# Memory stored with its features on partitions, its squares summed by one VectorE reduction, its row totals taken one product group later

## The chip, the cores and the metric

The kernel runs on one core of a Trainium2 chip. Its time is the device time of one execution in microseconds (us). Before the change it is 976.28 us, the median of three runs (975.89 to 976.5). Inside a core, TensorE (PE in the profile, PEld for its weight loads) multiplies, VectorE (DVE) and ScalarE (ACT) work element by element, GpSimd (POOL) does the rest, and SyncE (SP) issues most transfers. All engines run their own instruction list in order and wait for one another through semaphores.

## The reference

One block of a hybrid encoder: 512 tokens of 1024 features pass an RMS norm and one wide projection, then three branches (a chunkwise mLSTM, a sparse attention that picks 128 keys per query, and a cross-attention into 256 memory tokens), each gated, merged and projected again. The change touches the start, where the memory's keys and values are made:

```python
def rms_norm(x, g):
    y = x32 * lax.rsqrt(jnp.mean(x32 * x32, axis=-1, keepdims=True) + EPS)
    return (y * g.astype(jnp.float32)).astype(x.dtype)
...
        mem_h = rms_norm(mem, mem_norm_g[l])          # mem: 256 tokens x 1024 features
        kv_m = mem_h @ w_mem_kv[l]                    # 1024 x 2048
        km = rms_norm(kv_m[..., :D_MEM].reshape(B, -1, MEM_HEADS, MEM_HD), mem_k_norm_g[l])
        vm = kv_m[..., D_MEM:].reshape(B, -1, MEM_HEADS, MEM_HD)
```

The memory's 1/sqrt factor belongs to a row of `mem`, so the kernel multiplies it in after the product (`kv_evac`); only the gain `mem_norm_g`, one number per feature, is multiplied in before.

## The kernel before

Every fp32 product is made of three single-pass products: an operand is split into a rounded high part and the rest, and high x high, low x high and high x low are added in PSUM. ScalarE writes the high parts (`w_hi`, `memT_hi`, `hT_hi`), VectorE subtracts them to get the low parts (`w_lo`, `memT_lo`, `hT_lo`). In the trace the memory's parts stand under the names `y_hi` and `y_lo`, whose space they use.

Weights come in panels of 1024 x 512, in halves `w_raw[:, 0]` and `w_raw[:, 1]`. The first two panels, of `w_mem_kv`, are cut into eight pieces (`PIECES`): pieces 0 to 3 are one k-tile (128 rows of weights) each, pieces 4 to 7 two k-tiles each. Each piece is loaded (`load_piece`), cast (`piece_high`, on ACT; piece 0 by DVE) and subtracted (`piece_low`, DVE). The next weights are the second half of panel 1 and panel 2, in quarters: `load_kv_half`, `half_high`, `half_low`.

At the start PE waits for the identity matrix, turns it 8 times (`warm`, results unused), and then turns the memory: `turn_tile(0..3)`, four 128x128 transposes each, through PSUM. `mem_high` (ACT) and `mem_low` (DVE) read these banks with the gain as scale, four operations per half tile. Between these stand the products `first_products(c, m, k0, k1)`: panel c, memory tile m, k-tiles k0 to k1; 96 products of 128x512 in all. After them comes `kv_panel(2, ...)`, whose first product waits for the seventh `w_first_lo`, the low part made by the first half of `half_low(0, 1, 2)`. Between its products PE turns the four tiles of `x` (`turn_tile(4..11)`), then one tile of small vectors (`vector_transposes`), and then makes the narrow product of 80 columns (L619, `hT` and `y` parts).

The memory's sums of squares are made by ACT (`square(0)`, `square(1)`, one accumulating pass over 1024 elements each, L1207). DVE turns a sum into mean plus epsilon (`variance`, L1822), POOL raises it to -0.5, and `kv_evac` on ACT multiplies by it.

DVE's list around there, in order: low parts of pieces 6 and 7 (L1865), four small operations on the rotary angles (L1900 to L1905), `half_low(1, 0, 1)` (two operations, L1878), `variance(0)`, `variance(1)`, seven more angle operations (L1910 to L1914), `variance(2)`, `variance(3)`, `half_low(0, 1, 2)`, and then the scaling of `x` (L1830) and its low parts (L1856).

Of the kernel before, what the change touches and what calls it, by code (L numbers as in the profile page):

```python
# [7 lines left out]
F32 = mybir.dt.float32  # L8
F32R = mybir.dt.float32r
I32 = mybir.dt.int32  # L10
ALU = mybir.AluOpType
# [3 lines left out]
P = 128  # L15
# [9 lines left out]
TURN_BANK = (0, 1, 0, 1, 2, 3, 0, 1, 2, 3, 0, 1)  # L25
# [3 lines left out]
FIRST_BANKS = ((0, 1), (2, 3))  # L29
WARM_TURNS = (8, 7)  # L30
# [111 lines left out]
def hybrid_block(nc, x, mem, positions, norm_g, mem_norm_g, w_in, conv_w, conv_b, mlstm_gate_b,  # L142
                 mlstm_norm_g, dsa_q_norm_g, dsa_k_norm_g, mem_q_norm_g, mem_k_norm_g,
                 w_mem_kv, w_branch, w_out, inv_freq, pos_cols, w_idx2, out):
    ctx = ExitStack()
    with ctx:
# [44 lines left out]
        mem_in = merged[:, 0:MT * D].rearrange("p (t n) -> p t n", t=MT)  # L191
        g_row = arena[:, 0:D]
        memg_rows = arena[0:KT, D:D + P]
        memg_col = cols[:, 0:KT]
# [3 lines left out]
        vec_rows = arena[0:92, 5 * D:5 * D + P]  # L198
# [130 lines left out]
        mem_landed = [sem(f"mem_landed{n}") for n in range(2 * MT)]  # L329
        g_landed, memg_landed = sem("g_landed"), sem("memg_landed")  # L330
        mem_hi = sem("mem_hi")
        half_turned, half_hi, half_lo = sem("half_turned"), sem("half_hi"), sem("half_lo")
# [52 lines left out]
        vec_cols = sem("vec_cols")  # L385
        memg_cols = sem("memg_cols")
# [9 lines left out]
        def turn_bank(n, k):  # L396

            return att[FIRST_BANKS[n][k // 2] if n < MT else TURN_BANK[n]]

        def half_tile(n):  # L400

            return (n % 2, n // 2) if n < 2 * MT else (n // 2, n % 2)

# [4 lines left out]
        wi, wkv, wo = w_in[0], w_mem_kv[0], w_out[0]  # L408
# [15 lines left out]
        def _(sp):  # L424
# [27 lines left out]
            def load_mem(n):  # L452
                m, half = half_tile(n)
                at = slice(half * 512, (half + 1) * 512)
                sp.dma_start(mem_in[:, m, at], mem[0, m * P:(m + 1) * P, at]).then_inc(mem_landed[n], 16)

            def load_piece(j, half, c0):
                kh, k0, k1 = PIECES[j]
                sp.dma_start(w_raw[:, kh, k0:k1, :], wkv[(half * KH + k0) * P:(half * KH + k1) * P, c0:c0 + 512]
                             .rearrange("(k p) n -> p k n", p=P))\  # L460
                    .then_inc(w_landed[kh] if j in LAST_PIECES else piece_landed[j], 16)
# [17 lines left out]
            load_kv_half(0, KV_PANEL[1], 512, 1)  # L479
            load_x(X_TILES[:2])  # L480
            load_kv_half(1, KV_PANEL[2], 2 * 512, 0)
            sp.dma_start(g_row, norm_g.partition_broadcast(P)).then_inc(g_landed, 16)
            load_x(X_TILES[2:3])
            load_kv_half(2, KV_PANEL[2], 2 * 512, 1)
            load_x(X_TILES[3:])
            with nc.allow_non_contiguous_dma(reason="a few columns of vectors"):
                sp.dma_start(idx2_raw, w_idx2).then_inc(idx2_landed, 16)
                sp.dma_start(vec_rows[0:64, :], conv_w[0].rearrange("j (b n) -> (j b) n", n=P)).then_inc(vec_landed, 16)
                sp.dma_start(vec_rows[64:80, :], conv_b[0].rearrange("(b n) -> b n", n=P)).then_inc(vec_landed, 16)
                sp.dma_start(vec_rows[80:88, :], mlstm_norm_g[0].rearrange("h (b n) -> (h b) n", n=P)).then_inc(vec_landed, 16)  # L490
                sp.dma_start(vec_rows[88:90, :], mem_q_norm_g[0].rearrange("(b n) -> b n", n=P)).then_inc(vec_landed, 16)
                sp.dma_start(vec_rows[90:92, :], mem_k_norm_g[0].rearrange("(b n) -> b n", n=P)).then_inc(vec_landed, 16)
# [4 lines left out]
            load(KV_PANEL[3], [(wkv, 3 * 512, 512)])  # L497
# [108 lines left out]
        def _(pe):  # L606
# [56 lines left out]
            def turn_tile(n):  # L663

                tile, half = half_tile(n)
                if n < 2 * MT:
                    pe.wait_ge(mem_landed[n], 16)
                else:
                    pe.wait_ge(x_scaled, tile - MT + 1)
                if n in (2, 3):  # L670
                    pe.wait_ge(xT_lo, n - 1)
                if n >= 6:
                    pe.wait_ge(xT_lo, n - 3)
                if n == 1:
                    pe.wait_ge(memg_cols, 2)
                for k in range(4):
                    if n < MT and k == 2:
                        ins.then_inc(half_turned, 1)
# [2006 lines left out]
```

## Time and profile before

| | |
|---|---|
| Median of three runs | 976.28 us |
| Lowest and highest | 975.89 and 976.5 us |
| Span of the profiled execution | 974.9 us |
| PE busy | 970.7 us |
| DVE, ACT, POOL busy | 649.9, 518.5, 246.0 us |
| DMA moved | 103.36 MB |

The page gives the span of the profiled execution, from its first to its last instruction, and no device time of its own; the span is 1.4 us under the median of the runs. Busy times are unions of an engine's instructions. A matmul's record is longer (0.39 us) than the step to the next one (about 0.23 us), since they overlap, so PE shows as busy even where it waits for a few tenths; the start times show such waits.

### The profile page before, as it was taken

The page shows a single profiled execution, that of the slowest core. Times are in us where ns is not written, and L with a number is a line of the kernel's source. Part 1 is how long each engine was busy: PE and PEld are TensorE (multiplying, and loading weights), DVE is VectorE, ACT ScalarE, POOL GpSimd, SP SyncE. Part 2 cuts the span into 40 slices and gives each one's busy share as a digit, 9 for nine tenths or more (in the row PEclk, how much of TensorE's full clock was granted, in tenths as well). Part 3 has the DMA queues.
Part 4 walks back from the last instruction along what each step waited for, and adds up shares of the span by engine and source line. Part 5 has one row for each costly group of instructions (what it writes and reads, how often), then busy time and mean ns, then how long its engine had stood idle before and what let it go on. Part 6 is the DMA issues. An engine that isn't in the chain of part 4 may idle for free.

```text
span 974.9 us, 13868 instructions
## 1 busy us (share of the span) xinstructions
PE 970.7 (100%) x4993; PEld 857.5 (88%) x4993; DVE 649.9 (67%) x1047; ACT 518.5 (53%) x790; POOL 246.0 (25%) x167
## 2 busy tenths in 40 slices
PE   9999999999999999999999999999999999999998
PEld 7888888898989989989898888898998989988887
DVE  6878987779565564653756443796776867735486
ACT  6977644445453453544447211776675857741351
POOL 0100822121011010010110800271622626106600
DMA  8624222112332322332322342707024050638412
GB/s 277 242 87 130 87 87 76 45 54 68 95 97 65 97 65 78 84 95 66 97 87 87 87 129 76 237 12 213 4 80 146 31 153 1 229 94 302 153 43 87
DMA packets 111622, 103.36 MB, mean 106 GB/s; under 512 B 4468, under 2 KB 95192, under 8 KB 111196
## 3 DMA queue, kind: packets, MB, share of 16 engines
q1 hardware_dynamic: 111564, 102.80, 33.5%
q8 instruction: 26, 0.43, 0.2%
q14 instruction: 16, 0.13, 0.0%
q10 hardware_dynamic: 16, 0.00, 0.0%
HBM read 98.59 MB, written 4.20 MB: 105 GB/s over the span
## 4 chain that ended last, share of the span: by engine, by line
PE 100%; POOL 0%; issue 0%; DVE 0%; POOLq 0%
PE proj L619 59%; PE proj L1064 9%; PE att L1091 7%; PE proj L1091 5%; PE att L1141 3%; PE proj L789 2%; PE att L946 2%; PE att L964 2%; PE att L886 1%; PE att L908 1%; PE proj L1021 1%; PE att L954 1%; PE att L935 1%; PE att L679 1%; PE att L1021 1%; PE proj L1141 1%
## 5 line engine op out<-in xcount | busy, mean ns | idle before, releaser
L1807 DVE TENSOR_TENSOR w_lo<-w_raw,w_hi 128x1536 fp32r<-128x1536 f32 (+1 forms) x58 | 124.0, 2138 | 134.8 <-ACT w_hi L1191 129.5
L1191 ACT ACTIVATE w_hi<-w_raw 128x1536 fp32r<-128x1536 f32 (+1 forms) x58 | 97.4, 1680 | 147.9 <-PE proj L619 147.7
L619 PE MATMUL proj<-hT_hi,w_hi 128*128 128x512 f32 x384 | 150.2, 391 | 0.0
L619 PE MATMUL proj<-hT_hi,w_lo 128*128 128x512 f32 x384 | 149.8, 390 | 0.0
L619 PE MATMUL proj<-hT_lo,w_hi 128*128 128x512 f32 x384 | 149.6, 390 | 0.0
L619 PE MATMUL proj<-w_hi,hT_hi 128*128 128x384 f32 (+1 forms) x280 | 96.7, 345 | 0.0
L619 PE MATMUL proj<-w_hi,hT_lo 128*128 128x384 f32 (+1 forms) x280 | 95.3, 340 | 0.0
L619 PE MATMUL proj<-w_lo,hT_hi 128*128 128x384 f32 (+1 forms) x280 | 95.1, 340 | 0.0
L619 PEld LDWEIGHTS proj<-hT_hi,w_lo 128*128 128x128 f32 x384 | 72.1, 188 | 15.2
L619 PEld LDWEIGHTS proj<-hT_lo,w_hi 128*128 128x128 f32 x384 | 72.1, 188 | 14.5
L619 PEld LDWEIGHTS proj<-hT_hi,w_hi 128*128 128x128 f32 x384 | 72.1, 188 | 14.5
L619 PE MATMUL proj<-y_hi,w_hi 128*128 128x512 f32 x192 | 75.4, 393 | 0.0
L619 PE MATMUL proj<-y_lo,w_hi 128*128 128x512 f32 x192 | 74.8, 389 | 0.0
L619 PE MATMUL proj<-y_hi,w_lo 128*128 128x512 f32 x192 | 74.7, 389 | 0.0
L2574 POOL TENSOR_TENSOR arena<-arena 128x1024 f32<-128x1024 f32 x8 | 15.2, 1896 | 229.9 <-ACT arena L1466 229.9
L619 PEld LDWEIGHTS proj<-w_hi,hT_hi 128*128 128x128 f32 x280 | 52.6, 188 | 1.4
L619 PEld LDWEIGHTS proj<-w_lo,hT_hi 128*128 128x128 f32 x280 | 52.6, 188 | 1.4
L619 PEld LDWEIGHTS proj<-w_hi,hT_lo 128*128 128x128 f32 x280 | 52.5, 188 | 1.0
L2299 DVE TENSOR_TENSOR w_lo<-w_raw,w_hi 128x1536 fp32r<-128x1536 f32 (+1 forms) x21 | 35.3, 1682 | 23.4 <-ACT w_hi L1593 23.4
L2605 POOL TENSOR_TENSOR w_raw<-merged,w_raw 128x384 f32<-128x384 f32 x32 | 41.9, 1351 | 29.8 <-DVE w_lo L2299 29.8
L1593 ACT ACTIVATE w_hi<-w_raw 128x1536 fp32r<-128x1536 f32 (+1 forms) x21 | 29.1, 1387 | 31.4 <-POOL w_raw L2605 12.9
L619 PEld LDWEIGHTS proj<-y_hi,w_lo 128*128 128x128 f32 x192 | 36.0, 188 | 7.5
(445 smaller groups left out, 2399.3 us busy)
## 6 DMA issues: line engine op xcount, KB each, us to landing
w_raw<-w_in_in SPq DMA_DIRECT2D x106, 256.0 KB, 3.2
w_raw<-w_in_in SPq DMA_DIRECT2D x32, 512.0 KB, 4.4
w_raw<-w_in_in SPq DMA_DIRECT2D x6, 1024.0 KB, 5.3
w_raw<-w_mem_kv_in SPq DMA_DIRECT2D x10, 512.0 KB, 7.2
yF<-x_in SPq DMA_DIRECT2D x8, 512.0 KB, 7.9
w_raw<-w_branch_in SPq DMA_DIRECT2D x16, 256.0 KB, 3.5
w_raw<-w_branch_in SPq DMA_DIRECT2D x4, 1024.0 KB, 6.4
w_raw<-w_branch_in SPq DMA_DIRECT2D x8, 512.0 KB, 5.5
```

Of the source, the lines that this page charges most:

```text
L619: ins = mm(ps, lhs[a](k, k0), rhs[b](k, k0), start=(first and k == 0 and j == 0), stop=(last and k == KH - 1 and j == 2))
L789: ins = mm(banks[2 * c + m][:, :], memT[a][:, k, m * P:(m + 1) * P], (w_hi, w_lo)[b][:, c, k % KH, :], start=(k == 0 and j == 0), stop=(k ...
L946: ins = mm(att[(t + 2) % 4][:, 0:(t + 1) * P], b_qT[a][:, t * P:(t + 1) * P], b_kT[b][:, 0:(t + 1) * P], start=(j == 0), stop=(j == 2))
L964: ins = mm(att[2][:, s * P:S], v[:, s, :], b_pT[p][:, 4 * s * P:(3 * s + TT) * P], start=(s == 0 and j == 0), stop=(s == TT - 1 and j == 2))
L1064: ins = mm(banks[b][:, :], w[a][:, k, e * P:(e + 1) * P], hT[b_][:, kh * KH + k, :], start=(kh == 0 and k == 0 and j == 0), stop=(kh == 1 ...
L1091: ins = mm(to[t][:, 0:UNIT_N], lhs[a](k, t), w[b][:, k, :], start=(start and k == 0 and j == 0), stop=(k == KH - 1 and j == 2), skip_group ...
L1141: ins = mm(to[t][:, :], lhs[a](k, t), w[b][:, k, :], start=(start and k == 0 and (a, b) == (0, 0)), stop=(k == KH - 1 and (a, b) == parts[ ...
L1191: A_(w_hi[:, kh, :, 0:n], w_raw[:, kh, :, 0:n], ACT.Copy).then_inc(w_hi_done, 1)
L1593: A_(operand(op_hi, n), raw_of(n, first), ACT.Copy).then_inc(op_high, 1)
L1807: V.tensor_tensor(w_lo[:, kh, :, 0:n], w_raw[:, kh, :, 0:n], w_hi[:, kh, :, 0:n].bitcast(F32), ALU.subtract).then_inc(w_lo_done, 1)
L2299: V.tensor_tensor(operand(op_lo, n), raw_of(n, first), operand(op_hi, n).bitcast(F32), ALU.subtract)\
L2605: ins = G.tensor_tensor(dst[:, at], left[:, at], right[:, at], ALU.subtract)
```

## The change

The memory is given to the kernel with its features on partitions, its gain in front (`mem_t`, 128 x 2056); the weights `w_mem_kv` are given as 128 x 4 x 8 x 512, so that the k-tiles of one panel lie side by side; the 92 columns of small vectors are given turned. So the memory's 16 transposes, the gain's one and the vectors' one are gone from PE. `mem_high` and `mem_low` read SBUF, one operation of 256 columns for each k-tile, 8 of each where there were 16. ACT squares the memory in two operations without accumulation (`mem_square`); DVE sums the squares of each partition over the eight k-tiles in one `tensor_reduce`, and two products with a column of ones sum over partitions and put the row totals in PSUM, from where `mem_variance` reads both. PE starts with one product of ones and then 17 turns of the identity, with 4 more after the first product group. The products now take both memory tiles for a piece, and the row totals stand behind the group of panel 1, k-tiles 4 and 5. ACT issues the first two memory loads; SP loads the first tile of `x` before pieces 6 and 7.

```diff
+MEM_PIECES = ((0, 1), (1, 2), (2, 4), (4, 8))
-WARM_TURNS = (8, 7)
+WARM_TURNS = 17
...
+        mem_sq = arena[:, 2 * D:4 * D]
+        mem_total = arena[:, 8 * D:8 * D + MEM]
...
-            load_mem(0)
             load_piece(0, 0, 0)
-            load_mem(1)
             load_piece(1, 0, 0)
+            load_mem(2)
             load_piece(2, 0, 0)
             load_piece(3, 0, 0)
-            load_piece(4, 0, 512)
-            load_mem(2)
-            load_piece(5, 0, 512)
+            load_piece(4, 0, 1)
+            load_piece(5, 0, 1)
             load_mem(3)
+            load_x(X_TILES[:1])
             sp.wait_ge(w_lo_done, 1)
             load_piece(6, 1, 0)
             load_piece(7, 1, 0)
...
-            def vector_transposes():
-                pe.wait_ge(vec_landed, 16 * 5)
-                pe.wait_ge(xT_lo, 9)
-                turn(att[2][:, 0:92], vec_rows, ident[0:92, 0:92]).then_inc(vec_cols, 1)
+            def mem_row_totals():
+                pe.wait_ge(mem_summed, 1)
+                for m in range(MT):
+                    ins = mm(att[1][:, m:m + 1], mem_total[:, m * P:(m + 1) * P], ones[:, :], start=True, stop=True)
+                ins.then_inc(mem_totals, 1)
...
+            pe.wait_ge(warm_set, 1)
+            mm(att[3][:, 0:P], warm_src, warm_src, start=True, stop=True)
             pe.wait_ge(ident_set, 1)
...
+            first_products(1, 4, 6, (w_first_hi, 5), (w_first_lo, 6), 6)
+            mem_row_totals()
+            first_products(1, 6, 8, (w_hi_done, 4), (w_lo_done, 4), 8, (proj_done[2], proj_done[3]))
...
+            def mem_square(half):
+
+                for n in ((0, 1, 2), (3,))[half]:
+                    act.wait_ge(mem_landed[n], 16)
+                A_(mem_sq[:, half * D:(half + 1) * D].rearrange("p (k n) -> p k n", k=KH),
+                   memT_raw[:, half * KH:(half + 1) * KH], ACT.Square).then_inc(mem_squared, 1)
...
+            mem_square(0)
+            for k in range(KH, KT):
+                mem_high(k)
             piece_high(6)
+            mem_square(1)
             piece_high(7)
-            square(0)
             half_high(1, 0, 2, (w_used, 2))
-            square(1)
...
+            dve.wait_ge(mem_squared, 2)
+            V.tensor_reduce(mem_total, mem_sq.rearrange("p (k n) -> p n k", k=KT), mybir.AxisListType.X, ALU.add).then_inc(mem_summed, 1)
             half_low(1, 0, 1)
-            variance(0)
-            variance(1)
+            mem_variance()
             for part in (TWO_PI_HI, TWO_PI_MID, TWO_PI_LO):
```

How the instructions stand on two engines, before and after. First VectorE, from the low parts of pieces 6 and 7 to the first operation of the second angle group; before:

```order
L1865 TENSOR_TENSOR w_lo<-w_raw,w_hi 128x1024 [waits w_first_hi]
L1865 TENSOR_TENSOR w_lo<-w_raw,w_hi 128x1024 [waits w_hi_done]
L1900 CAST small<-small 128x4 [waits ang_landed]
L1902 TENSOR_TENSOR arena<-arena,small 128x256 [waits dve_step]
L1904 TENSOR_SCALAR arena<-arena 128x256 [waits dve_step]
L1905 TENSOR_SCALAR arena<-arena 128x256 [waits dve_step]
L1878 TENSOR_TENSOR w_lo<-w_raw,w_hi 128x1024 [waits w_first_hi,dve_step]
L1878 TENSOR_TENSOR w_lo<-w_raw,w_hi 128x1024 [waits w_hi_done]
L1822 TENSOR_SCALAR small<-small 128x1 [waits x_ssq] x2
L1910 SCALAR_TENSOR_TENSOR arena<-arena 128x256
```

VectorE at the same place after the change:

```order
L1817 TENSOR_TENSOR w_lo<-w_raw,w_hi 128x1024 [waits w_first_hi]
L1817 TENSOR_TENSOR w_lo<-w_raw,w_hi 128x1024 [waits w_hi_done]
L1851 CAST small<-small 128x4 [waits ang_landed]
L1853 TENSOR_TENSOR arena<-arena,small 128x256 [waits dve_step]
L1855 TENSOR_SCALAR arena<-arena 128x256 [waits dve_step]
L1856 TENSOR_SCALAR arena<-arena 128x256 [waits dve_step]
L1858 TENSOR_REDUCE arena<-arena 128x256 [waits mem_squared,dve_step]
L1830 TENSOR_TENSOR w_lo<-w_raw,w_hi 128x1024 [waits w_first_hi]
L1830 TENSOR_TENSOR w_lo<-w_raw,w_hi 128x1024 [waits w_hi_done]
L1787 TENSOR_SCALAR small<-att 128x2 [waits mem_totals]
L1862 SCALAR_TENSOR_TENSOR arena<-arena 128x256
```

The reduction has come in ahead of the two low parts of `half_low(1, 0, 1)`, and behind them an operation that waits for PE's row totals stands where two stood that waited for ACT's sums. The angle operations and `half_low(0, 1, 2)` follow it as before.

Now TensorE, from the last product groups of panel 1 to the first product of `kv_panel(2)`; before:

```order
L789 MATMUL proj<-w_hi,y_hi 128x512 [waits w_first_hi]
L789 MATMUL proj<-w_hi,y_hi 128x512
L789 MATMUL proj<-w_hi,y_lo 128x512 x2
L789 MATMUL proj<-w_lo,y_hi 128x512 [waits w_first_lo]
L789 MATMUL proj<-w_lo,y_hi 128x512
L789 MATMUL proj<-w_hi,y_hi 128x512 [waits w_hi_done]
L789 MATMUL proj<-w_hi,y_hi 128x512
L789 MATMUL proj<-w_hi,y_lo 128x512 x2
L789 MATMUL proj<-w_lo,y_hi 128x512 [waits w_lo_done]
L789 MATMUL proj<-w_lo,y_hi 128x512
...
L619 MATMUL proj<-w_hi,y_hi 128x512 [waits w_first_lo,bank_empty0]
```

TensorE from the group of panel 1, k-tiles 4 and 5, on, after the change:

```order
L767 MATMUL proj<-w_lo,y_hi 128x512 [waits w_first_lo,mem_high_of]
L767 MATMUL proj<-w_lo,y_hi 128x512 x3
L767 MATMUL proj<-w_hi,y_lo 128x512 [waits mem_low_of]
L767 MATMUL proj<-w_hi,y_lo 128x512 x3
L666 MATMUL att<-ones,arena 128x1 [waits mem_summed]
L666 MATMUL att<-ones,arena 128x1
L767 MATMUL proj<-w_hi,y_hi 128x512 [waits w_hi_done,mem_high_of]
L767 MATMUL proj<-w_hi,y_hi 128x512 x3
L767 MATMUL proj<-w_lo,y_hi 128x512 [waits w_lo_done,mem_high_of]
L767 MATMUL proj<-w_lo,y_hi 128x512 x3
...
L607 MATMUL proj<-w_hi,y_hi 128x512 [waits w_first_lo,bank_empty0]
```

Between the row totals and the first product of `kv_panel(2)` there is now one group of 12 products; the first product of `kv_panel(2)` waits for the same low part as before.

## Rows read from the trace of the kernel before

**Rows 1.** The page: busy us of each engine, and the chain that ended last.
```profile
PE 970.7 (100%) x4993; PEld 857.5 (88%) x4993; DVE 649.9 (67%) x1047; ACT 518.5 (53%) x790; POOL 246.0 (25%) x167
...
PE 100%; POOL 0%; issue 0%; DVE 0%; POOLq 0%
```

**Rows 2.** Busy us by stretch: PE, PEld, DVE, ACT, POOL; clock, DMA share, GB/s.
```profile
7.90:30.59 22.69, 22.69 (x105) 18.19 (x103) 18.44 (x39) 18.20 (x33) 3.23 (x4) 1.00 0.96 341
30.59:45.38 14.79, 14.73 (x82) 12.30 (x81) 12.68 (x18) 12.76 (x21) 1.10 (x2) 1.00 0.65 229
45.38:974.90 929.52, 926.95 (x4784) 821.45 (x4784) 616.39 (x984) 484.28 (x731) 240.51 (x153) 1.00 0.32 98
20.69:30.61 9.92, 9.92 (x46) 8.20 (x45) 8.64 (x21) 8.45 (x13) 3.23 (x4) 1.00 1.04 403
```

**Rows 3.** Timeline of PE, first 16 us: start, us, line, tiles, [idle before <-releaser].
```profile
1.54 1.97 PE L772 MATMUL att<-ident 128*128 128x128 f32 x8 [1.54 <-POOL ident L2534]
...
5.97 0.78 PE L789 MATMUL proj<-w_hi,y_hi 128*128 128x512 f32 x1
6.54 0.63 PE L789 MATMUL proj<-w_lo,y_hi 128*128 128x512 f32 x1
6.97 0.63 PE L789 MATMUL proj<-w_hi,y_lo 128*128 128x512 f32 x1
...
13.23 0.60 PE L679 MATMUL att<-ident,merged 128*128 128x128 f32 x4
13.59 0.70 PE L789 MATMUL proj<-w_hi,y_hi 128*128 128x512 f32 x2
```

**Rows 4.** Timeline of PE, 29 to 47 us.
```profile
29.68 1.07 PE L789 MATMUL proj<-w_lo,y_hi 128*128 128x512 f32 x4
30.59 0.39 PE L619 MATMUL proj<-w_hi,y_hi 128*128 128x512 f32 x1
...
45.07 0.24 PE L687 MATMUL att<-ident,arena 92*128 92x92 f32 x1
45.38 0.43 PE L619 MATMUL proj<-hT_hi,y_hi 128*80 128x512 f32 x1
```

**Rows 5.** Timeline of DVE.
```profile
22.01 1.23 DVE L1878 TENSOR_TENSOR w_lo<-w_raw,w_hi 128x1024 fp32r<-128x1024 f32 x1
...
24.91 0.21 DVE L1822 TENSOR_SCALAR small<-small 128x1 f32<-128x1 f32 x2
25.04 1.34 DVE L1910 SCALAR_TENSOR_TENSOR arena<-arena 128x256 f32<-128x256 f32 x3
...
27.61 0.21 DVE L1822 TENSOR_SCALAR small<-small 128x1 f32<-128x1 f32 x2
28.25 2.36 DVE L1878 TENSOR_TENSOR w_lo<-w_raw,w_hi 128x1024 fp32r<-128x1024 f32 x2 [0.43 <-ACT w_hi L1252]
...
44.55 1.28 DVE L1856 TENSOR_TENSOR hT_lo<-att,hT_hi 128x512 fp32r<-128x512 f32 x2
46.37 2.29 DVE L1807 TENSOR_TENSOR w_lo<-w_raw,w_hi 128x2048 fp32r<-128x2048 f32 x1 [0.53 <-ACT w_hi L1191]
```

**Rows 6.** Timeline of ACT.
```profile
17.09 1.11 ACT L1242 ACTIVATE w_hi<-w_raw 128x1024 fp32r<-128x1024 f32 x1
18.36 1.06 ACT L1242 ACTIVATE w_hi<-w_raw 128x1024 fp32r<-128x1024 f32 x1 [0.16 <-DMA w_raw<-w_mem_kv_in]
19.32 1.04 ACT L1207 ACTIVATE arena<-merged 128x1024 f32<-128x1024 f32 x1
```

**Rows 7.** Timeline of SP, the queue that issues the loads.
```profile
5.90 1.00 SPq L455 DMA_DIRECT2D merged<-mem_in  x1
12.17 0.89 SPq L459 DMA_DIRECT2D w_raw<-w_mem_kv_in  x2
```

**Rows 8.** Groups of DVE by form: us busy, mean ns of one, idle before.
```profile
L2182 DVE TENSOR_REDUCE small<-arena 128x8 f32<-128x1024 f32 x8 | 9.6, 1204 | 0.0
```

**Rows 9.** One line's matmuls: count, ns min/median/max, first and last start.
```profile
L879 PE MATMUL att<-ones,arena x32: 166/250/250, 118.6 to 204.3; 128*128 128x1 f32 x32
```

More of the change, by code:

```diff
@@ L496, in _ @@
             load(IDX_PANEL, [(wi, C_QI, 512)])
-            load(KV_PANEL[3], [(wkv, 3 * 512, 512)])
+            for kh in range(2):
+                sp.wait_ge(w_lo_done, KV_PANEL[3] * 2 + (kh - 1))
+                sp.dma_start(w_raw[:, kh], w_kv[:, 3, kh * KH:(kh + 1) * KH]).then_inc(w_landed[kh], 16)
             with sp.Fori(0, M_HEADS) as h:
@@ L772, in warm @@
                     turn(att[3][:, 0:P], ident[:, :], ident[:, :])
+            pe.wait_ge(warm_set, 1)
+            mm(att[3][:, 0:P], warm_src, warm_src, start=True, stop=True)
             pe.wait_ge(ident_set, 1)
-            warm(WARM_TURNS[0])
-            pe.wait_ge(memg_landed, 16)
-            turn(att[2][:, 0:KT], memg_rows, ident[0:KT, 0:KT]).then_inc(memg_cols, 1)
-            turn_tile(0)
-            warm(WARM_TURNS[1])
-            def first_products(c, m, k0, k1, high=(), low=(), mem_low=(), weights_last=True):
-                orders = (((0, 0), high), ((1, 0), mem_low), ((0, 1), low))
-                if not weights_last:
-                    orders = (orders[0], orders[2], orders[1])
-                for j, ((a, b), wait) in enumerate(orders):
-                    if wait:
-                        pe.wait_ge(*wait)
-                    for k in range(k0, k1):
-                        ins = mm(banks[2 * c + m][:, :], memT[a][:, k, m * P:(m + 1) * P], (w_hi, w_lo)[b][:, c, k % KH, :],
-                                 start=(k == 0 and j == 0), stop=(k == KT - 1 and j == 2))
-                return ins
@@ new lines, in first_products @@
+            def first_products(c, k0, k1, high, low, mem_ready, done=()):
+                for j, (a, b, wait) in enumerate(((0, 0, high), (0, 1, low), (1, 0, None))):
+                    pe.wait_ge(mem_low_of if a else mem_high_of, mem_ready)
+                    if wait is not None:
+                        pe.wait_ge(*wait)
+                    for m in range(MT):
+                        for k in range(k0, k1):
+                            ins = mm(banks[2 * c + m][:, :], memT[a][:, k, m * P:(m + 1) * P], (w_hi, w_lo)[b][:, c, k % KH, :],
+                                     start=(k == 0 and j == 0), stop=(k == KT - 1 and j == 2))
+                        if done and j == 2:
+                            ins.then_inc(done[m], 1)
+                return ins
@@ L1227, in high, with mem_high @@
+            def mem_high(k):
+                act.wait_ge(mem_landed[0], 16)
+                act.wait_ge(mem_landed[(0, 1, 2, 2, 3, 3, 3, 3)[k]], 16)
+                A_(memT_hi[:, k], memT_raw[:, k], ACT.Copy, scale=memg_col[:, k:k + 1]).then_inc(mem_high_of, 1)
             def high(n):
                 act.wait_ge(x_turned, n + 1)
-                i, half = half_tile(n)
-                c = X_TILES[i - MT]
-                A_(hT_hi[:, half * 4:half * 4 + 4, c * P:(c + 1) * P],
+                c = X_TILES[n // 2]
+                A_(hT_hi[:, n % 2 * 4:n % 2 * 4 + 4, c * P:(c + 1) * P],
@@ L1268, in kv_evac @@
                 if i == 0:
[L1269 removed]
+                    act.wait_ge(x_rstd, 1)
                 if i < 2:
@@ L1894, in _ @@
             piece_low(5)
-            mem_low(2)
-            mem_low(3)
+            for k in range(KH, KT):
+                mem_low(k)
             piece_low(6)
```

280 lines of the change are left out of this document (110 added, 170 removed).

## The prediction, as recorded before the changed kernel was measured

> **What bounds the kernel now.** I read the page first: PE is busy 970.7 of 974.9 us and the chain that ended last lies on PE to 100% [rows 1]. The next view, busy time by stretch, says that this holds from the start: PE is busy in all of 7.90 to 30.59, in 14.73 of 14.79 us after it, and in 926.95 of 929.52 us after that [rows 2]. So the time is the start of PE's real work, plus its work, plus its waits, and no other engine counts until PE waits for it. The change ends ahead of the narrow product that starts at 45.38 [rows 4]; all that PE does behind it is as before. My question is therefore when that product starts. The timelines show that the others run close behind PE in the first 46 us: DVE finishes the low part that `kv_panel(2)` waits for at 28.25 + 1.23 = 29.48 [rows 5], and PE takes it up from 30.59 [rows 4], a slack of 1.1 us.
>
> **What PE gains.** The first product starts at 5.97, since the turns issued ahead of it end only then [rows 3]. After the change 17 turns follow `ident` (1.54); eight took 1.97 us with their last one's drain, so 0.21 to 0.25 each and about 3.7 in all: PE is free at 5.2, 0.8 us earlier. The cast and the first load are about as early as before. The first group is six products at the slow pace: 6.54 to 6.97 is 0.43 us, the lower level of 1.2 GHz (512 columns in 0.43), whatever the granted clock column says; by 29.68 four products take 0.91, 0.23 each, the level of 2.4 GHz [rows 3, 4]. Six slow ones take 2.6, the four turns behind them 0.4 to 0.9, so 90 products remain at 8.3. At 0.2275 they take 20.5 us: 28.8. The row totals add PE time: the nearest rows are the products with a column of ones, 250 ns long each [rows 9], of which a pair stands for each fp32 product, at about 0.11 from one to the next; 4 x 0.11 = 0.45. So with no wait PE would be at the start of `kv_panel(2)` at 29.2 in place of 30.59: 1.4 us gained. The eight transposes at 13.23 (0.36 us for four, and four more like them later) are part of it [rows 3]. Behind that point the vectors' transpose goes, 45.07 to 45.38 [rows 4]; but the narrow product then waits for the low part at 44.55 + 0.64 = 45.19 [rows 5] plus some 0.05, so 0.1 of its 0.31 us is gained, if the rest keeps its distances. The 16 operations of `mem_high` and of `mem_low` become 8 of each of double width; both engines reach the same later rows after waits for DMA or ACT, and I cost that at nothing: if this cover fails it is under 0.5 us in the change's favour.
>
> **What the change adds on DVE.** It must be followed from when DVE is through with piece 7. Before, ACT cast the last piece at 18.36, released by its DMA, and DVE reached `half_low(1, 0, 1)` at 22.01 [rows 5, 6]. Two things act on that moment. SP issued its last early load at 5.90 and, held by a semaphore, the next at 12.17 [rows 7]; the first tile of `x`, 0.52 MB, now fills that gap. At 403 GB/s [rows 2] it takes 1.3 us, so pieces 6 and 7 land between 1.3 us earlier (the queue had stood empty for as long as the tile takes) and 1.0 later. And on ACT half of the memory's squares, about 1.0 us as in L1207's 1.04, stands between the casts of pieces 6 and 7 [rows 6]: 17.1 + 1.0 + 1.0 is 19.1 with the old landings, and 18.4 if piece 6 lands 0.7 earlier. I take DVE at 22.0 again, between 20.8 and 23.0.
>
> Then comes the reduction. The nearest row is a reduction over 1024 elements, 1.204 us [rows 8]; 1024 more cost DVE 2.29 - 1.23 = 1.06 us in the subtraction of 2048 against 1024 [rows 5]. So 2.27 us: DVE is at 24.3, the first half of `half_low(1, 0, 1)` is done at 25.5, and PE, which needs it for its fifth product of the group of k-tiles 4 and 5 and could be there at 28.8 - 5.46 + 0.91 = 24.3, waits. Its eight products end at 25.55 + 1.82 = 27.4.
>
> **The row totals.** PE issues them at 27.4; PE is free again at 27.8, and DVE has both totals at about 28.0. DVE has been idle since the second half of `half_low`, and behind its wait are queued the seven angle operations, two variances and `half_low(0, 1, 2)`. From the variance at 24.91 to the end of the pair at 27.61 + 0.21 = 27.82 the same list took 2.9 us [rows 5], with one variance more (0.13): 2.8 now, to 30.8. Then 1.23 us for the low part: 32.0, and PE has it at 32.1. PE has by then had only one group, 12 x 0.2275 = 2.73 us, and has been free since 27.8 + 2.73 = 30.55. It waits 1.5 us. So `kv_panel(2)` starts at 32.1 and not at 30.59: 1.5 later. This last wait does not depend on when the weights land; it is 28.0 - 27.8 + 2.8 + 1.23 + 0.05 - 2.73, 1.55, as long as PE does not come later for another reason. With the 0.1 of the vectors' transpose the sum is +1.4 us: the span goes from 974.9 to 976.3, and the median, 1.4 above the span, from 976.28 to **977.7 us**.
>
> **A rule against it.** The reduction reads its 2048 squares with a step of 256 elements, 1024 bytes; no row here shows DVE with such a step, and the one at 1204 ns reads neighbours [rows 8]. The Trainium skill, "Advanced Engine Details and Errata", section Memory Cachelines, says that SBUF is read in lines of 16 bytes and that accesses that each hit another line are slower; by that rule the reduction takes longer than 2.27 us, and the skill's rule is one of the rivals below.
>
> **The rivals.** (A) As worked out, 977.0 to 978.5, most likely 977.7. Chance 0.45. (B) Slower: the step of 1024 bytes makes each element cost twice, and the reduction takes 4.4 instead of 2.27. PE already waits for it, so all 2.1 us go onto the path: 979.8. It decides from 0 on, since nothing covers it. Nothing in the rows speaks for or against; chance 0.2. (C) The weights land 1.3 us or more earlier. Then PE is bound by itself up to the row totals: it issues them at 28.8 - 2.73 = 26.1, DVE has them at 26.7, its list ends at 26.7 + 2.8 + 1.23 = 30.7, PE starts at 30.75. That is 0.15 later than before, less 0.1: 976.3. The DMA share of 0.96 in 7.90 to 30.59 [rows 2] speaks against much room. Chance 0.2. (D) The `x` tile in front costs its full 1.0 us on pieces 6 and 7, and the waits for the earlier pieces grow too: 978.7. Chance 0.1. (E) Faster: the wait for the row totals does not show, because DVE gets through its list in the time of the group, and the 1.4 us and the 0.3 us both arrive, with the faster pace set in sooner by some tenths: 974.3 or less. Rows 5 speak against it: 2.8 + 1.23 us of listed work against 2.73. Chance 0.05.
>
> **How the numbers follow.** The time is that of A. The range leaves out E and the far end of B: from 976.2, the low end of C, to 980.0. About 0.2%, 1.95 us, is what a measurement of this kernel can tell from no change: the bounds are 974.3 and 978.2. Faster is E, 0.05. Slower is B, D and about a sixth of A: 0.2 + 0.1 + 0.07 = 0.37. The rest, 0.58, is the same.
>
> **What would show it.** The timeline of PE should have a gap of 1.3 to 1.8 us before the first product of `kv_panel(2)` (before: none), released by DVE's `w_lo`, and one of 0.5 to 1.3 before the low product of panel 1, k-tile 4. DVE should sit idle for some 1.3 us until PE's row totals, and its reduction should read 2.2 to 2.4 us; 3 us or more is B. The first real product should start at 5.2. If the gap ahead of `kv_panel(2)` is under 1 us, my account of DVE's list is wrong; if the narrow product starts before 45.0, the whole forecast is.

## The result, and the profile after

The changed kernel takes 978.49 us (978.29 to 978.67, 11 executions); the kernel before took 976.07 (975.65 to 977.25, 11) in the same series. The ratio is 1.0021, with a 95% interval of 1.0013 to 1.0028: slower by 2.4 us in medians. The forecast was 977.7, in a range of 976.2 to 980.0, and the most likely answer was "the same". 978.49 lies 0.3 us past the bound of 978.2 that I had set for that, so the change is slower, if only just; I had given slower a chance of 0.37. One execution in the series of e9 took 1070.2 us at a granted clock of 0.85, and is left out of that run's figures.

The page of the changed kernel (busy us, and the chain that ended last), against [rows 1]:

```profile
PE 970.1 (99%) x4987; PEld 856.7 (88%) x4987; DVE 653.9 (67%) x1038; ACT 516.9 (53%) x780; POOL 245.9 (25%) x166
...
PE 97%; DVE 1%; DMA 1%; ACT 0%; issue 0%; ACTq 0%
```

PE has 0.6 us less work, and the span is 976.5 against 974.9. The chain has left PE for 3% of the time. Where it does so stands in the timeline of PE (start, us, line, tiles, [idle before <-releaser]), against [rows 3, 4]:

```profile
1.65 3.83 PE L752 MATMUL att<-ident 128*128 128x128 f32 x17
5.13 1.20 PE L767 MATMUL proj<-w_hi,y_hi 128*128 128x512 f32 x2
...
23.11 1.07 PE L767 MATMUL proj<-w_hi,y_hi 128*128 128x512 f32 x4
25.57 1.16 PE L767 MATMUL proj<-w_lo,y_hi 128*128 128x512 f32 x4 [1.40 <-DVE w_lo L1830]
...
27.48 0.50 PE L666 MATMUL att<-ones,arena 128*128 128x1 f32 x4
27.84 1.18 PE L767 MATMUL proj<-w_hi,y_hi 128*128 128x512 f32 x4
...
32.15 0.47 PE L607 MATMUL proj<-w_hi,y_hi 128*128 128x512 f32 x1 [1.29 <-DVE w_lo L1830]
...
46.87 0.43 PE L607 MATMUL proj<-hT_hi,y_hi 128*80 128x512 f32 x1
```

The first product starts at 5.13 against 5.97. Then PE waits twice for a low part from DVE. The last of the four high products that begin at 23.11 starts at about 23.79. From there to 25.57 are 1.78 us, where a product takes 0.23 (1.55 lost); from the last product of the group, at 30.47, to `kv_panel(2)` are 1.68 us (1.45 lost). The narrow product starts at 46.87, before at 45.38. What follows it took 929.5 us before and 929.6 now.

The timeline of DVE tells why, against [rows 5]:

```profile
20.37 3.92 DVE L1858 TENSOR_REDUCE arena<-arena 128x256 f32<-128x2048 f32 x1
24.20 2.36 DVE L1830 TENSOR_TENSOR w_lo<-w_raw,w_hi 128x1024 fp32r<-128x1024 f32 x2
28.02 0.16 DVE L1787 TENSOR_SCALAR small<-att 128x2 f32<-128x2 f32 x1 [1.46 <-PE att L666]
28.10 1.33 DVE L1862 SCALAR_TENSOR_TENSOR arena<-arena 128x256 f32<-128x256 f32 x3
...
30.79 2.35 DVE L1830 TENSOR_TENSOR w_lo<-w_raw,w_hi 128x1024 fp32r<-128x1024 f32 x2
```

DVE was at the reduction at 20.37, not at the 22.0 I had taken, and spent 3.92 us in it, not 2.27. The two misses cancel to 0.02 us, which is luck. It then sat idle for 1.46 us until PE's row totals, with seven angle operations and the next low part queued behind that wait.

DVE came to the reduction early because the weights landed early: pieces 4 to 7 at 9.78, 11.06, 14.90 and 16.16, where it had been 12.18, 14.10, 17.04 and 18.33. SP waits for DVE's low part of piece 3 before it issues pieces 6 and 7, and that word came 1.8 us sooner. Its row, against [rows 7]:

```profile
10.34 0.80 SPq L446 DMA_DIRECT2D w_raw<-w_mem_kv_in  x2
```

### The profile page after: what moved, and what is told of

Read it like the earlier page. It is cut to its first block, busy times and chain, and to the rows that moved or that the text cites. A ratio compares the mean times of both kernels' runs of the same rounds, so it can differ in the third digit from the quotient of the medians.

```text
span 976.5 us, 13847 instructions
## 1 busy us (share of the span) xinstructions
PE 970.1 (99%) x4987; PEld 856.7 (88%) x4987; DVE 653.9 (67%) x1038; ACT 516.9 (53%) x780; POOL 245.9 (25%) x166
## 4 chain that ended last, share of the span: by engine, by line
PE 97%; DVE 1%; DMA 1%; ACT 0%; issue 0%; ACTq 0%
PE proj L607 59%; PE proj L1032 9%; PE att L1059 7%; PE proj L1059 5%; PE att L1109 3%; PE att L914 2%; PE att L932 2%; PE att L854 1%; PE att L876 1%; PE proj L989 1%; PE att L922 1%; PE att L903 1%; PE att L989 1%; PE proj L1109 1%; DMA merged<-mem_in 1%; PE att L1002 0%
## 5 line engine op out<-in xcount | busy, mean ns | idle before, releaser
L1553 ACT ACTIVATE w_hi<-w_raw 128x1536 fp32r<-128x1536 f32 (+1 forms) x21 | 29.1, 1385 | 29.8 <-POOL w_raw L2557 10.9
```

What stands on the lines that cost most here:

```text
L1553: A_(operand(op_hi, n), raw_of(n, first), ACT.Copy).then_inc(op_high, 1)
```

## Experiments

Where a run is compared with the kernel after, the ratios to the kernel before are set side by side, since each series has its own executions of it: its median was 976.53 us beside e1 to e4, 976.36 beside e5 to e8, and 976.68 beside e9 to e11. The ratio of the kernel after is 1.0021. 0.001 of ratio is 1 us. The interval of a ratio reaches some 0.9 us to either side, so a difference of less than that between two runs is only as good as the traces beside it.

**The row totals read late.**

```diff
-            mem_variance()
             for part in (TWO_PI_HI, TWO_PI_MID, TWO_PI_LO):
 ...
+            mem_variance()
             variance(2)
```

> One edit to the changed kernel: mem_variance, the operation of VectorE that waits for PE's row totals, stands behind the seven angle operations, just ahead of variance(2). Theory (DVE's list): in the changed kernel VectorE idled 1.46 us for the row totals while the angle operations stood behind that wait, and PE then waited 1.45 us for the low part ahead of kv_panel(2) (32.15 in place of 30.70). With the angle work (28.10 to 30.66, 2.6 us) done inside that wait, the low part is ready at about 30.6 and the PE gap ahead of kv_panel(2) falls from 1.45 to under 0.2 us; the other gap, 1.56 us at 23.79, stays. Time about 1.4 us under the changed kernel: 977.1. Rival (the order of the loads or of the products makes the loss, and the gap only sits where PE meets it): the gap moves elsewhere, the time stays at 978.5.

Measured: 978.62 us, 1.0022 (1.0013 to 1.0031). No gain, so the theory in this form fell. The trace shows the loss under a new name; PE, POOL, ACT and DVE of this kernel:

```profile
31.64 0.50 PE L607 MATMUL proj<-w_hi,y_hi 128*128 128x512 f32 x1 [1.02 <-ACT merged L1228]
...
46.91 0.43 PE L607 MATMUL proj<-hT_hi,y_hi 128*80 128x512 f32 x1 [0.48 <-DVE hT_lo L1808]
...
29.14 1.66 POOL L2493 TENSOR_TENSOR small<-small,minus_half 128x2 f32<-128x2 f32 x1 [27.07 <-DVE small L1783]
...
30.90 1.26 ACT L1228 ACTIVATE merged<-proj,small 128x512 f32<-128x512 f32 x2 [5.37 <-POOL small L2493]
...
35.18 2.36 DVE L1830 TENSOR_TENSOR w_lo<-w_raw,w_hi 128x1024 fp32r<-128x1024 f32 x2 [0.88 <-ACT w_hi L1209]
```

The same POOL and ACT operations in the kernel after:

```profile
28.34 0.74 POOL L2493 TENSOR_TENSOR small<-small,minus_half 128x2 f32<-128x2 f32 x1 [26.27 <-DVE small L1787]
...
29.17 1.27 ACT L1228 ACTIVATE merged<-proj,small 128x512 f32<-128x512 f32 x2 [3.80 <-POOL small L2493]
```

The row totals feed a second chain, which I had left out: DVE's mean, POOL's power, ACT's `kv_evac(0, 0)`, which frees bank 0, for which the first product of `kv_panel(2)` waits as well. Read behind seven operations, the totals reach POOL at 29.14 (28.34 in the kernel after). POOL takes 1.66 us and not 0.74: it now stands beside a low part of 1.2 us on DVE, which starts at 29.02, and not beside angle operations of 0.44 us. So ACT is 1.7 us later, and bank 0 is late. Even so `kv_panel(2)` starts at 31.64, 0.5 us earlier than in the kernel after. The late ACT takes that back further on: DVE waits 0.88 us for a high part ahead of 35.18, and PE 0.48 us for a low part of `x` ahead of the narrow product, which starts at 46.91 (46.87 in the kernel after).

**The squares stored so that the reduction reads neighbours.**

```diff
-                A_(mem_sq[:, half * D:(half + 1) * D].rearrange("p (k n) -> p k n", k=KH),
+                A_(mem_sq.rearrange("p (n k) -> p k n", k=KT)[:, half * KH:(half + 1) * KH],
 ...
-            V.tensor_reduce(mem_total, mem_sq.rearrange("p (k n) -> p n k", k=KT), ...
+            V.tensor_reduce(mem_total, mem_sq.rearrange("p (n k) -> p n k", k=KT), ...
```

> One edit to the changed kernel: ScalarE stores the squares with the eight k-tiles of a column side by side, so the reduction of 2048 elements into 256 sums reads neighbours instead of elements 1024 bytes apart; the sums are the same. Theory (the step): the reduction took 3.92 us for 2048 elements, 1.9 ns each, because of the step; it falls to about 2.3 us, DVE is at half_low(1, 0, 1) at 22.7, its first half is done at 23.9, and the PE gap of 1.56 us at 23.79 falls to under 0.1. The gap ahead of kv_panel(2) stays at 1.45. Time about 1.5 us under the changed kernel: 977.0. ScalarE now writes with a step of 32 bytes; its two squares may become longer than 1.05 us, and if each grows by over 1 us that comes back as a later cast of piece 7. Rival (the number of sums: 256 short sums cost more than 8 long ones, whatever the step): the reduction stays near 3.9 us and nothing else moves.

Measured: 978.57 us, 1.0021 (1.0012 to 1.0030). The time did not move, but the rows did; ACT's squares and DVE's reduction:

```profile
16.78 2.19 ACT L1176 ACTIVATE arena<-merged 128x1024 f32<-128x1024 f32 x1
...
22.31 2.29 DVE L1858 TENSOR_REDUCE arena<-arena 128x256 f32<-128x2048 f32 x1
```

The same 256 sums of eight took 2.29 us with neighbours and 3.92 with a step of 1024 bytes: the step is the cause of the 1.6 us between them, and 2.29 is close to the 2.27 I had predicted, which so held for a reduction without it. But ACT now writes with a step of 32 bytes, and each half of the squares takes 2.17 to 2.19 us where it took 1.04. The cast of piece 7 moves from 16.84 to 18.76, DVE reaches the reduction at 22.31, and PE's idle time ahead of the low products is 1.65 us (1.40 in the kernel after). The price moved to the other engine.

**The sum over k-tiles on POOL, the totals read late.** Three additions on POOL (1024, 512 and 256 elements per partition) in place of DVE's reduction, and the edit of e1.

> Two edits to the changed kernel: the sum over the k-tiles is taken off VectorE and made by GpSimd in three additions (1024, 512 and 256 columns), and mem_variance stands behind the angle operations as in the late-variance run. GpSimd is idle from 2 to 28 us in the changed kernel, and has the squares at 16.9; with 1.9 us for an addition of 1024 columns, as in the rows of its later additions, the three take about 3.5 us and end near 20.5, 7 us ahead of PE's row totals. Theory (DVE's list): both PE gaps go, kv_panel(2) starts at about 29.1 (before the change: 30.59; changed: 32.15), and the narrow product at 43.9 to 44.5. Time about 3.0 us under the changed kernel, 975.5, and 0.6 or more under the kernel before, whatever of the 0.8 us outside the spans remains. Rival (the x chain of high and low parts binds next): half of it returns as a wait ahead of the narrow product, 976.5.

Measured: 977.93 us, 1.0014 (1.0005 to 1.0023), 0.7 us better than the kernel after and 2.4 worse than expected. POOL, then DVE:

```profile
16.88 2.42 POOL L2491 TENSOR_TENSOR arena<-arena 128x1024 f32<-128x1024 f32 x1 [14.81 <-ACT arena L1176]
19.37 2.16 POOL L2492 TENSOR_TENSOR arena<-arena 128x512 f32<-128x512 f32 x1
...
17.70 2.67 DVE L1817 TENSOR_TENSOR w_lo<-w_raw,w_hi 128x1024 fp32r<-128x1024 f32 x1 [0.67 <-ACT w_hi L1199]
20.30 1.26 DVE L1851 CAST small<-small 128x4 f32<-128x4 int32 x1
```

While POOL's additions run, DVE stands: a subtraction of 1.23 us takes 2.67 and ends 1.07 after POOL's first addition, and a cast of 0.16 us takes 1.26 and ends within 0.05 us of POOL's second. So the work moved to POOL was largely paid on DVE: of the 3.83 us that DVE no longer spends in the reduction it gains 1.07, and comes to the next low part at 23.13 and not at 24.20. The Trainium skill, "SBUF — State Buffer", section SBUF: two separate sides, says of the port pair that the two share: "The shared pair is an **exclusive lock**, not a bandwidth split". These rows agree: the subtraction and the cast end only after POOL's additions, and POOL's second addition, of half the size, takes 2.16 us where the first took 2.42. Behind it, bank 0 was late as in e1: `kv_panel(2)` starts at 30.78, 1.4 us earlier than in the kernel after, and PE again waits 0.49 us ahead of the narrow product.

**Fewer identity turns.** `WARM_TURNS` from 17 to 8.

> One edit to the changed kernel: 8 turns of the identity instead of 17 ahead of the first product (the four behind the first group stay). The first product waits in any case for the cast of piece 0 (done at 4.69) and the high part of the first k-tile (done at 5.01). Theory (the turns fill a wait and do nothing else that lasts): PE idles from about 3.5 to 5.1, the first product stays at 5.1, and by 23 us PE is where it was, since VectorE's list makes both later gaps: time within 0.2 us of the changed kernel, 978.5. Rival (the turns buy the faster clock): in the changed kernel the products go over from 0.43 us to 0.23 us a step between 6.1 and 6.7; without the turns they do so later, by up to 2 us, PE arrives up to 1 us later at the gap at 23.79 and the gap takes that up, so the gap shrinks and the time still stays; only if the slow pace lasts over 3 us longer does the time grow.

Measured: 978.63 us, 1.0022 (1.0013 to 1.0031), but 978.37 to 979.98 from one execution to the next. With PE waiting for DVE twice, the turns hardly show in the median. The profiled execution is the slowest, and its 1.5 us are not PE's pace: pieces 6 and 7 land at 16.38 and 17.62, 1.5 us later than in the kernel after, DVE comes to the reduction at 21.85, and PE still waits 0.93 us ahead of the low products. Why they landed late there, no run shows. Whether the turns are worth anything is for e11.

**Three additions on DVE in place of the reduction.**

```diff
-            V.tensor_reduce(mem_total, mem_sq.rearrange("p (k n) -> p n k", k=KT), ...
+            then(V.tensor_tensor(mem_sq[:, 0:D], mem_sq[:, 0:D], mem_sq[:, D:2 * D], ALU.add))
+            then(V.tensor_tensor(mem_sq[:, 0:512], mem_sq[:, 0:512], mem_sq[:, 512:D], ALU.add))
+            V.tensor_tensor(mem_total, mem_sq[:, 0:MEM], mem_sq[:, MEM:2 * MEM], ALU.add).then_inc(mem_summed, 1)
```

> The kernel after, with the one reduction on VectorE replaced by three additions of neighbouring elements (1024 + 1024, 512 + 512, 256 + 256 per partition). Theory (the 3.92 us of the reduction come from its step of 1024 bytes, and DVE is what PE waits for there): the three read 1.23, 0.70 and 0.43 us, 2.4 with their gaps, DVE is 1.5 us earlier, the gap of PE ahead of the low products of panel 1, k-tiles 4 and 5 shrinks from 1.40 to 0 to 0.2 us, the gap of 1.3 us ahead of kv_panel(2) stays, and the median falls from 978.5 to 977.0. Rival 1 (any sum over 2048 elements costs DVE 3.9 us): additions take as long in sum and nothing changes, 978.5. Rival 2 (PE's two gaps are one loss: what is saved in the first is lost again ahead of kv_panel(2)): the first gap goes, the second grows to 2.8, 978.5.

Measured: 977.11 us, 1.0007 (0.9998 to 1.0016). DVE, then PE:

```profile
20.64 1.23 DVE L1858 TENSOR_TENSOR arena<-arena 128x1024 f32<-128x1024 f32 x1
21.90 0.69 DVE L1859 TENSOR_TENSOR arena<-arena 128x512 f32<-128x512 f32 x1
22.62 0.43 DVE L1860 TENSOR_TENSOR arena<-arena 128x256 f32<-128x256 f32 x1
...
24.33 1.17 PE L767 MATMUL proj<-w_lo,y_hi 128*128 128x512 f32 x4
...
30.92 0.47 PE L607 MATMUL proj<-w_hi,y_hi 128*128 128x512 f32 x1 [1.29 <-DVE w_lo L1830]
```

From 20.64 to the next low part at 22.96 DVE needs 2.3 us, not 3.83. The first gap is gone, the second is as it was, and the time falls by 1.4 us; no execution of the one kernel (976.92 to 977.50) comes near one of the other (978.29 to 978.67).

**The row totals read between the third and the fourth angle operation.** The edit of e1, with `mem_variance()` behind the loop over `part`.

> The kernel after, with the operation that reads the row totals moved on VectorE from ahead of the seven angle operations to between the third and the fourth. Theory (the gap ahead of kv_panel(2) is DVE's wait for PE's row totals with its list queued behind; moving the wait behind all seven had only handed the loss to the chain DVE, POOL, ACT that frees bank 0): with three operations ahead, DVE is busy while it would have waited (26.56 to 27.9), the power on POOL starts at about 28.4 as before, ACT frees bank 0 at 29.8, the low part is there at 30.6, and kv_panel(2) starts at 30.6 to 30.8 in place of 32.15: 977.1. Rival (the gap belongs to the totals, wherever they are read): start still at 31.6 or later and 978.2 to 978.6, as with the wait behind all seven.

Measured: 977.19 us, 1.0008 (0.9999 to 1.0017). DVE, POOL and PE:

```profile
28.35 0.16 DVE L1787 TENSOR_SCALAR small<-att 128x2 f32<-128x2 f32 x1 [0.27 <-PE att L666]
...
28.66 0.71 POOL L2493 TENSOR_TENSOR small<-small,minus_half 128x2 f32<-128x2 f32 x1 [26.59 <-DVE small L1787]
...
31.11 0.47 PE L607 MATMUL proj<-w_hi,y_hi 128*128 128x512 f32 x1
```

DVE's idle time falls from 1.46 to 0.27 us, POOL is quick again, and PE takes `kv_panel(2)` up without a wait. The second gap is gone and the first (1.38 here) stays.

**Both edits.**

> Both edits together: three additions in place of the reduction, and the row totals read between the third and the fourth angle operation. Theory: the two gaps of PE are separate and both go; kv_panel(2) starts at 29.3 in place of 32.15, the narrow product some 2.5 to 2.9 us earlier, median 975.6 to 976.0, which is at or just below the kernel before (976.1 to 976.5). Rival (PE's gain in the first gap is taken back by the next wait, for bank 0 or for the scaled x): start at 30 or later, or a new gap of over 0.5 us ahead of the narrow product, median 976.5 to 977.5.

Measured: 975.81 us (975.50 to 976.17), 0.9994 (0.9985 to 1.0003). No gap is left; PE:

```profile
24.26 1.09 PE L767 MATMUL proj<-w_lo,y_hi 128*128 128x512 f32 x4
...
29.48 0.47 PE L607 MATMUL proj<-w_hi,y_hi 128*128 128x512 f32 x1
...
44.22 0.43 PE L607 MATMUL proj<-hT_hi,y_hi 128*80 128x512 f32 x1
```

The savings add up: 0.0014 and 0.0013 apart, 0.0027 together, 2.6 us. The narrow product starts 1.2 us earlier than before the change. Behind it the profiled execution takes 929.9 us, where it was 929.5; no run shows why. Against the kernel before, this is the fastest version tried, by 0.55 us in medians; its interval still holds 1.

**The weights laid out so that a load has runs of 2 KB.** The loads are the same, in the same order; their slices follow the new layout.

```diff
...
-    arrays['w_mem_kv'] = ...reshape(KT, P, 4, 512).transpose(1, 2, 0, 3))
+    arrays['w_mem_kv'] = ...reshape(KT, P, 4, 512).transpose(1, 0, 2, 3))
```

> The kernel after, with w_mem_kv given as 128 x 8 x 4 x 512 and not as 128 x 4 x 8 x 512: the same loads in the same order, but a piece of two k-tiles comes as 256 runs of 2 KB (as before the change) and not as 128 of 4 KB. Theory (the weights landed some 2 us earlier than before the change because of the larger runs: 0.5 MB every 1.28 us, 410 GB/s, where it had been 240 to 330): the landings of pieces 4 to 7 go back by 1 to 2 us, DVE reaches its reduction 1 to 2 us later, PE's gap ahead of the low products of panel 1, k-tiles 4 and 5 or ahead of the groups before grows by as much, 979.5 to 980.3. Rival (the earlier landings come from what is loaded in which order and by which queue, not from the size of the runs; a 2 KB packet took 84 ns and a 4 KB one 159 ns in the traces, nearly the same rate): landings within 0.3 us of those of the kernel after, 978.5.

Measured: 979.89 us (978.74 to 981.99, 8 executions), 1.0034 (1.0023 to 1.0044). Time as the theory had it, but only part of the early landings goes back: pieces 4 and 5 land at 10.42 and 11.77 (9.78 and 11.06 in the kernel after; 12.18 and 14.10 before the change), pieces 6 and 7 at 16.33 and 17.61 (14.90 and 16.16; 17.04 and 18.33). SP issues pieces 6 and 7 at 10.85 (10.34), and DVE reaches the reduction at 21.80. What the run length costs is clear for pieces 4 and 5, 0.6 and 0.7 us (with runs of 4 KB piece 4 landed at 9.76 to 9.99 in the profiled executions of the kernel after, e4, e7, e10 and e11). The 1.4 us on pieces 6 and 7 are not shown to be its doing: in the profiled execution of e4 they landed as late with runs of 4 KB.

**The first two memory loads issued by SP.** The two `act.dma_start` of the memory removed, `load_mem(0)` and `load_mem(1)` put ahead of pieces 0 and 1 on SP.

> The kernel after, with the first two memory loads issued by SP in turn with pieces 0 and 1, as before the change, and not by ACT. Question: why the pieces land some 2 us earlier than before the change; the run with 2 KB runs gave back only 0.6 us of it on pieces 4 and 5 (and 1.4 us on 6 and 7). Theory (a second queue fills the early microseconds, and SP, whose issues cost about 0.45 us each, is through two issues sooner): pieces 3 to 5 land 0.8 to 1.2 us later, piece 6, which SP issues on DVE's word, 0.5 to 1.0 later; the first product starts at 5.3 to 5.8 in place of 5.13. DVE reaches its reduction up to 1.0 us later and the median rises to 979.0 to 979.5. Rival (the bytes and their rate set the landings from piece 3 on, not who issues them): pieces 3 to 7 land within 0.3 us of those of the kernel after, 978.5.

Measured: 982.32 us (980.34 to 983.19, 5 executions), 1.0050 (1.0037 to 1.0063). The direction is the theory's, the size is not: 2.9 us by the ratios, where 0.5 to 1.0 were expected. Pieces 3, 4 and 5 land at 10.54, 11.83 and 13.11, each 2.05 us later than in the kernel after, and SP issues pieces 6 and 7 at 11.95 and not at 10.34. The first product, expected at 5.3 to 5.8, starts at 4.89. Busy time by stretch (us; PE, PEld, DVE, ACT, POOL; clock, DMA share, GB/s), first of the kernel after, then of this one:

```profile
5.00:8.00 3.00, 3.00 (x14) 2.44 (x13) 1.67 (x4) 1.45 (x5) 0.00 (x0) 1.00 1.01 373
```

```profile
5.00:8.00 3.00, 2.54 (x14) 1.63 (x12) 1.69 (x4) 0.92 (x2) 0.00 (x0) 1.00 0.82 212
...
28.00:32.00 4.00, 3.80 (x12) 3.12 (x12) 1.19 (x2) 1.06 (x1) 0.00 (x0) 0.57 0.79 244
```

With all loads on one queue the rate between 5 and 8 us is 212 GB/s, near the 233 of the kernel before, and not 373. DVE comes to the reduction at 23.09. The rest of the loss is PE's clock. PE now waits 2.79 us from start to start for the low part, and the products after it run at a pace of 0.39 to 0.43 us until 31.5 us, the level of 1.2 GHz, with a granted clock of 0.57 between 28 and 32 us. From the first of them, at 28.20, to the next group at 32.06 pass 3.86 us; the kernel after takes 2.27 for the same (25.57 to 27.84), so the clock costs 1.6 us. It did not fall in every execution: three of the five have a mean clock of 0.998 and take 982.32 to 983.19 us, two have 1.000 and take 980.34 and 980.96.

```profile
28.20 1.76 PE L769 MATMUL proj<-w_lo,y_hi 128*128 128x512 f32 x4 [2.40 <-DVE w_lo L1830]
29.76 1.91 PE L769 MATMUL proj<-w_hi,y_lo 128*128 128x512 f32 x4
```

In the profiled execution of e8 the same wait was 2.62 us, and the pace stayed; PE, then its stretch:

```profile
26.95 1.16 PE L767 MATMUL proj<-w_lo,y_hi 128*128 128x512 f32 x4 [2.23 <-DVE w_lo L1830]
...
28.00:32.00 4.00, 4.00 (x21) 3.21 (x19) 2.42 (x8) 1.65 (x4) 0.74 (x1) 1.00 0.95 258
```

But two of the eight executions of e8 have a mean clock of 0.998, and they are its two slowest, 980.76 and 981.99 us. So these runs give no length of wait that is safe.

**The first tile of x loaded later.** `load_x(X_TILES[:1])` taken from ahead of piece 6 and loaded with the second tile.

> The kernel after, with the first tile of x loaded behind pieces 6 and 7 and the first half of the next weights, together with the second tile, as before the change. Theory (SP issues pieces 6 and 7 at 10.34, while the tile of x is still ahead of them in the queue until 13.61, so the tile costs them its own 1.28 us): piece 6 lands at 13.6, piece 7 at 14.9, ACT's squares and DVE's low parts move up, DVE reaches its reduction 1.0 to 1.3 us earlier, PE's gap ahead of the low products of panel 1, k-tiles 4 and 5 shrinks from 1.4 to 0.1 to 0.5 us, 977.2 to 977.5. Rival (the tile fills a gap in which the queue would be empty; the pieces land no earlier, or ACT and DVE are busy with the memory's second half until then): under 0.4 us on DVE, 978.1 to 978.5.

Measured: 978.08 us, 1.0014 (1.0005 to 1.0023). Piece 6 lands at 13.90 (14.90), piece 7 at 15.29 (16.16), so the tile does cost them 1.0 and 0.9 us. But DVE reaches the reduction at 20.00, only 0.37 earlier: ACT, with its casts and squares, was the later one. That is the rival, which had under 0.4 us on DVE. The ratio is 0.7 us lower, within its interval, and the span 0.2 us.

**Eight turns where PE does not wait.** The kernel of e7, with `WARM_TURNS` 8.

> The kernel with three additions in place of the reduction and the row totals read between the third and the fourth angle operation (975.8, PE without a wait from 8 us on), now with 8 identity turns and not 17. With 8 turns and the two gaps of PE in place the median had not moved (978.63 against 978.49), though in the profiled execution the pace of 0.43 us for a product lasted to 10.7 us and not to 6.5. Theory (more turns shorten the slow pace, and this was hidden because PE waited for DVE later on): with the gaps gone it shows, 976.2 to 977.3, with a wider spread between executions. Rival (the turns are worth nothing): 975.8, the spread as with 17.

Measured: 977.01 us (975.62 to 978.01), 1.0003 (0.9994 to 1.0012), against 0.9994 with 17 turns: 0.9 us, and a spread of 2.4 us where it was 0.7. The two intervals overlap; the traces say the same as the medians. PE of this kernel:

```profile
5.62 1.22 PE L767 MATMUL proj<-w_hi,y_hi 128*128 128x512 f32 x2 [2.05 <-ACT y_hi L1183]
6.63 1.06 PE L767 MATMUL proj<-w_lo,y_hi 128*128 128x512 f32 x2
...
9.05 1.20 PE L767 MATMUL proj<-w_hi,y_hi 128*128 128x512 f32 x2
10.05 0.69 PE L767 MATMUL proj<-w_lo,y_hi 128*128 128x512 f32 x2
```

The same group in e7:

```profile
7.95 0.70 PE L767 MATMUL proj<-w_hi,y_hi 128*128 128x512 f32 x2
```

PE is idle for 2.05 us behind the turns, and pairs of products take 1.06 us, the slow pace, up to 10 us; in e7 it ended at 7.1. The second group starts at 9.05 and not at 7.95, and the span is 1.2 us longer, 975.3 against 974.1. The turns help, and the kernel after hid it behind its waits.

## Why the prediction was right or wrong

- **PE's start.** Predicted 5.2, measured 5.13. PE is then ready for the low products of k-tiles 4 and 5 at 24.0, where I had 24.3, mostly since the slow pace ended earlier: the first six products and the four turns took 2.6 us, to 7.74, and not 3.1.
- **When DVE comes to the reduction.** Predicted 22.0 (20.8 to 23.0), measured 20.37, so outside my bounds. The step that failed is the landing of pieces 6 and 7, bounded at 1.3 us earlier: they landed 2.1 us earlier. I had costed the tile of `x` in front of them, which costs them 1.0 us but DVE only 0.37 (e10), and left their issue, which a semaphore holds, at the 12.17 of [rows 7]. It came at 10.34, 1.8 us earlier, and I had given nothing to what brings the earlier pieces forward: the memory loads on a second queue, 2.05 us on pieces 3 to 5 and 1.6 us on this issue (e9), and the longer runs, 0.6 to 0.7 us on pieces 4 and 5 (e8).
- **The reduction.** Predicted 2.27 (4.4 in rival B), measured 3.92. The mis-sized term of the sum. 2.27 was the cost with neighbours (2.29 in e2). The rule I had weighed against it, of the Trainium skill, "Advanced Engine Details and Errata", section Memory Cachelines, points the right way: with a step of 1024 bytes the reduction took 1.7 times as long. That the 16-byte line is the reason, no run here shows, as none tries a shorter step on DVE. I should have given B more than 0.2, as the only row for the case without a step could say nothing against it.
- **The gap at k-tiles 4 and 5.** Predicted low products at about 25.55, row totals at 27.4; measured 25.57 and 27.48. The value is right by luck, for its two parts are not: the conditions of rivals B and C both came true, and their errors of 1.6 us stood against each other. B alone would have made the time some 1.6 us longer; C alone, with a reduction as short as I had it, is nearly e5, 1.4 us shorter. The gap itself, which I had put at 0.5 to 1.3 us, was 1.40 by its row, as PE was there 0.3 us sooner than I had it. e5 shows that this gap belongs to the reduction.
- **The wait for the row totals.** Predicted a gap of 1.55 ahead of `kv_panel(2)` and its start at 32.1, with DVE idle for 1.3; measured 1.45, 32.15 and 1.46. e6 takes away this gap alone, and with it 1.3 us. What the prediction lacked was the second consumer, bank 0 by POOL and ACT. In the kernel after it is free at about 29.8, 0.9 us before PE could use it at 30.7; it decides how late the totals may be read (e1).
- **From trace to median.** The narrow product was to be 1.4 us later in all and was 1.49. But I added 1.4 us to the span of the profiled execution to get the median. In later series an execution of the kernel before takes 1.8 us more than its span (976.69 us with 974.9), so the profiled one was probably 0.4 above its median, and 976.3 + 1.8 would have been 978.1. That makes half of the miss of 0.8 us; the traced span was 0.2 longer than worked out, and the profiled run itself is 0.2 under its median.

So where did the gain go? Without the two gaps the change is worth 0.55 us against the kernel before (e7), and nothing that can be told from noise once the turns are 8 (e11). The strided reduction gives back 1.4 us and the wait for the row totals 1.3.

## What to carry to other kernels

Where a reduction is moved between engines, look at the step in which it reads, and at the step in which its input is written: here a step of 1024 bytes in a read and of 32 bytes in a write cost 1.6 us on an operation of 2.3 and 1.1 us on one of 1.0, and a tree of additions over neighbours avoided both. A wait put into an engine's list costs what is queued behind it, and moving it back may only hand the loss to the next consumer of the same value: follow all of them, then place the wait where the engine has just enough other work in front. When two estimates bring a forecast to the right number, read both from the trace before believing either.

## What I had not expected of the hardware

- ACT's write of 1024 squares with a step of 32 bytes took 2.18 us, with neighbours 1.04 (e2).
- POOL and DVE hold one another up both ways: beside POOL's addition DVE's 1.23 us became 2.67 (e3), beside DVE's low part POOL's 0.74 became 1.66 (e1).
- Two loads of 0.13 MB issued by ACT and not by SP raised the rate between 5 and 8 us from 212 to 373 GB/s, and brought the pieces behind them 2.05 us forward (e9). Why one queue is slower there is open: the share of busy time of the DMA engines was 0.82, so they were partly without work, and no run tells whether SP's issuing or the queue itself held them back.
- A wait of 2.79 us on PE was followed by 3 us at half the clock (e9), one of 2.62 us was not (e8); but in two more executions of e9 the mean clock stayed at 1.000 and in two of e8 it fell to 0.998, and how long PE waited in these, no trace shows.
